# The first three tiles of a fused mixer kernel: loaded together by channel blocks, token rows on another queue

## The diff under test

The first three tiles are loaded from a new input `first_t`, laid out by partition, channel block, tile, token, so that one transfer brings one or two channel blocks of all three tiles. Five parts (blocks 0, 1, 2-3, 4-5, 6-7) of `w_kif` and of the tiles alternate on SyncE's queue. Their raw form lies across the first three raw buffers. TensorE goes through the parts channel block by channel block, three tiles in each. `lo_set` rises by three once all parts are split. The eight norm columns of the small input come on ScalarE's queue, the rest of it after the parts. The token rows are issued by ScalarE, from job 0 on, and squared by the table `ROW_AT`. 17 warm-ups instead of 18.

```diff
-WARM_UP = 18
+WARM_UP = 17
-FIRST_PARTS = [("w", 0), ("a", 0), ("w", 1), ("w", 2), ("a", 1), ("w", 3), ("a", 2), ("b", 0), ("w", 4), ("w", 5), ("w", 6), ("w", 7),
-               ("b", 1), ("b", 2)]
+PARTS = [(0, 1), (1, 2), (2, 4), (4, 6), (6, 8)]
+ROW_AT = [2, 3, 4, 5, 6, 7, 8, 9, 9, 10, 11, 11, 12, 13]
...
+        XF = RAW[:, 0:FIRST_TILES, :].rearrange("p t n -> p (t n)").rearrange("p (k t n) -> p k t n", k=KB, t=FIRST_TILES)
...
-                sp.dma_start(SM[:, :], small_in).then_inc(const_in, 16)
-                for part, i in FIRST_PARTS:
-                    if part == "w":
-                        sp.dma_start(WKR[:, i, :], w_kif[i]).then_inc(wk_in[i], 16)
-                    elif part == "a":
-                        sp.dma_start(RAW[:, i, 0:HALF_KB * P], tiles_t[i, :, 0:HALF_KB * P]).then_inc(half_in[i], 16)
-                    else:
-                        sp.dma_start(RAW[:, i, HALF_KB * P:], tiles_t[i, :, HALF_KB * P:]).then_inc(raw_in[i], 16)
+                for part, (k0, k1) in enumerate(PARTS):
+                    sp.dma_start(WKR[:, k0:k1, :], w_kif[:, k0:k1, :]).then_inc(wk_in[part], 16)
+                    sp.dma_start(XF[:, k0:k1], first_t[:, k0:k1]).then_inc(first_in[part], 16)
+                sp.dma_start(SM[:, KB:], small_in[:, KB:]).then_inc(const_in, 16)
                 load(FIRST_TILES)
                 sp.dma_start(QK[:, :, :], x_own).then_inc(xo_in, 16)
-                load_rows(0)
-                load_rows(1)
                 for j in range(4, NJ):
...
                     load(j)
-                    if 2 <= j - 2 < NPRE:
-                        load_rows(j - 2)
... ScalarE
+                def load_rows(i):
+                    if i >= 2:
+                        act.wait_ge(squared, i - 1)
+                    act.dma_start(ROWS[:, i % 2, :], tiles_r[i]).then_inc(rows_in[i % 2], 16)
...
+                act.dma_start(SM[:, 0:KB], small_in[:, 0:KB]).then_inc(norm_in, 16)
                 act.wait_ge(warm_set, 1)
                 nc.scalar.activation(JUNK[:, 0:1], ones[:, 0:1], ACT.Copy)
+                act.wait_ge(norm_in, 16)
+                for part, (k0, k1) in enumerate(PARTS):
+                    act.wait_ge(wk_in[part], 16)
+                    for k in range(k0, k1):
+                        wk_high(k)
+                    act.wait_ge(first_in[part], 16)
+                    nc.scalar.activation(WH[:, 0:FIRST_TILES, k0:k1], XF[:, k0:k1].rearrange("p k t n -> p t k n"), ACT.Copy).then_inc(first_hi, 1)
                 nc.scalar.activation(GWH[:, :, :], WKR[:, :, NH * DQK:], ACT.Copy).then_inc(gw_hi, 1)
                 for j in range(NJ):
                     hi(j + AHEAD)
...
-                    if j < NPRE:
-                        square_rows(j)
+                    for i in range(NPRE):
+                        if ROW_AT[i] == j + 2 and i < 2:
+                            load_rows(i)
+                        if ROW_AT[i] == j:
+                            square_rows(i)
+                            if i + 2 < NPRE:
+                                load_rows(i + 2)
                     side(j)
                     evacuate(j)
... VectorE
+                for part, (k0, k1) in enumerate(PARTS):
+                    for k in range(k0, k1):
+                        wk_low(k)
+                    dve.wait_ge(first_hi, part + 1)
+                    nc.vector.tensor_tensor(WL[:, 0:FIRST_TILES, k0:k1], XF[:, k0:k1].rearrange("p k t n -> p t k n"),
+                                            WH[:, 0:FIRST_TILES, k0:k1].bitcast(F32), ALU.subtract).then_inc(first_lo, 1)
+                dve.wait_ge(first_lo, len(PARTS))
+                dve.sem_inc(lo_set, FIRST_TILES)
... TensorE
-                    for j, ks in ((0, (0, 1, 2)), (1, (0, 1, 2)), (0, (3,)), (1, (3,)), (2, (0, 1, 2, 3)),
-                                  (0, (4, 5, 6, 7)), (1, (4, 5, 6, 7)), (2, (4, 5, 6, 7))):
-                        pe.wait_ge(half_lo if ks[0] < HALF_KB else lo_set, j + 1)
-                        for k in ks:
-                            pe.wait_ge(wk_lo, k + 1)
+                    for part, (k0, k1) in enumerate(PARTS):
+                        pe.wait_ge(first_lo, part + 1)
+                        pe.wait_ge(wk_lo, k1)
+                        for k, j in [(k, j) for k in range(k0, k1) for j in range(FIRST_TILES)]:
                             last = keys(j, k)
```

More of the change, by code:

```diff
@@ L81 @@
 H0 = S0 + 11
-WARM_UP = 18
+WARM_UP = 17
 FIRST_TILES = 3
-HALF_KB = KB // 2
-FIRST_PARTS = [("w", 0), ("a", 0), ("w", 1), ("w", 2), ("a", 1), ("w", 3), ("a", 2), ("b", 0), ("w", 4), ("w", 5), ("w", 6), ("w", 7),
-               ("b", 1), ("b", 2)]
+PARTS = [(0, 1), (1, 2), (2, 4), (4, 6), (6, 8)]
+ROW_AT = [2, 3, 4, 5, 6, 7, 8, 9, 9, 10, 11, 11, 12, 13]
 FIRST_OUT = 2
@@ L95 @@
 AHEAD = NHL - 1
-assert V0 % 2 == 0
+assert V0 % 2 == 0 and len(ROW_AT) == NPRE
 SMALL = dict(norm=KB, head_norm=KB, final=KB, conv=CW * KB, b_if=2 * NH, m=NH, n=NH, conv_state=2 * KB,
@@ L135, in link, with build @@
         self.eng.wait_ge(self.sem, self.n)
-def build(nc, blocks, w_kif, tiles_t, tiles_r, x_own, small_in, state_c, y_out, ys_out, c_out, m_out, conv_out, cs_out, ns_out, ms_out, v_row):
+def build(nc, blocks, w_kif, first_t, tiles_t, tiles_r, x_own, small_in, state_c, y_out, ys_out, c_out, m_out, conv_out, cs_out, ns_out, ms_out, v_row):
     top, first = ExitStack(), ExitStack()
@@ L215, in build @@
         rows_in = [sem("rows_in0"), sem("rows_in1")]
-        wk_in = [sem(f"wk_in{j}") for j in range(KB)]
+        wk_in = [sem(f"wk_in{j}") for j in range(len(PARTS))]
+        norm_in = sem("norm_in")
         const_in, xo_in, xr_in, cd_in, out_done = (sem(n) for n in ("const_in", "xo_in", "xr_in", "cd_in", "out_done"))
@@ L241, in build @@
         gw_hi, gw_lo, og_mm, gt_set = sem("gate_w_hi"), sem("gate_w_lo"), sem("own_gates_mm"), sem("own_gates_rows")
-        half_in = [sem(f"half_in{j}") for j in range(FIRST_TILES)]
-        half_hi, half_lo = sem("half_hi"), sem("half_lo")
+        first_in = [sem(f"first_in{j}") for j in range(len(PARTS))]
+        first_hi, first_lo = sem("first_hi"), sem("first_lo")
         z_done, warm_set, rx_log, y_scaled, yr_set, y_last, ymean_set, y_turned, yact_set, ytail_set = (
@@ L392, in hi @@
                         return
-                    act.wait_ge(raw_in[j % NR], 16 * (j // NR + 1))
+                    act.wait_ge(raw_in[j % NR], 16 * (j // NR + (j % NR == FIRST_TILES)))
                     if j >= NHL:
@@ L399, in wk_high @@
                 def wk_high(k):
-                    act.wait_ge(wk_in[k], 16)
                     nc.scalar.activation(WKH[:, k, :], WKR[:, k, :], ACT.Copy, scale=small("norm", k)).then_inc(wk_hi, 1)
+                def load_rows(i):
+                    if i >= 2:
+                        act.wait_ge(squared, i - 1)
+                    act.dma_start(ROWS[:, i % 2, :], tiles_r[i]).then_inc(rows_in[i % 2], 16)
                 def square_rows(i):
@@ L578, in lo @@
                         return
-                    dve.wait_ge(hi_set, j + 1)
+                    dve.wait_ge(hi_set, j + 1 - FIRST_TILES)
                     high = WH[:, j % NHL].bitcast(F32)
@@ L873, in mix_low @@
                     nc.vector.tensor_tensor(mixL[:, i], TM[:, i], mixH[:, i].bitcast(F32), ALU.subtract).then_inc(mix_lo, 1)
[L875 to L886, removed]
+                dve.wait_ge(norm_in, 16)
+                for part, (k0, k1) in enumerate(PARTS):
[6 more added lines that the diff above has]
+                dve.sem_inc(lo_set, FIRST_TILES)
                 dve.wait_ge(gw_hi, 1)
                 nc.vector.tensor_tensor(GWL[:, :, :], WKR[:, :, NH * DQK:], GWH[:, :, :].bitcast(F32), ALU.subtract).then_inc(gw_lo, 1)
+                dve.wait_ge(const_in, 16)
                 nc.vector.tensor_scalar(cwh[:, :], small("conv"), 0.5, None, ALU.mult)
@@ L1195, in out @@
         return nc.dram_tensor(name, list(shape), F32, kind="ExternalOutput").ap()
-    build(nc, inp("blocks", len(BLOCKS), P, D), inp("w_kif", KB, P, KIF), inp("tiles_t", NPRE, P, D), inp("tiles_r", NPRE, P, D),
+    build(nc, inp("blocks", len(BLOCKS), P, D), inp("w_kif", P, KB, KIF), inp("first_t", P, KB, FIRST_TILES, P),
+          inp("tiles_t", NPRE, P, D), inp("tiles_r", NPRE, P, D),
           inp("x_own", P, KB, NX), inp("small_in", P, NSMALL), inp("state_c", P, NH, DHV),
@@ L1218 @@
     blocks = np.ascontiguousarray(np.stack([block(*b) for b in BLOCKS]))
-    w_kif = np.ascontiguousarray(np.concatenate([w_in[:, COL["k"]:COL["k"] + NH * DQK], w_in[:, COL["i"]:COL["i"] + 2 * NH]], 1).reshape(KB, P, KIF))
+    w_kif = np.ascontiguousarray(np.concatenate([w_in[:, COL["k"]:COL["k"] + NH * DQK], w_in[:, COL["i"]:COL["i"] + 2 * NH]], 1).reshape(KB, P, KIF).transpose(1, 0, 2))
     cols = lambda v: v.reshape(-1, P).T
@@ L1238 @@
                      pad_keep=everywhere(np.where(padded, np.float32(0), np.float32(1))), suffix=suffix)
```

(5 more changed lines are left out.)

## The program it belongs to

```python
xn = rmsnorm(x, norm_w)                       # x: 2048 tokens x 1024 channels, and 8 single tokens
proj = xn @ w_in                              # q, k, v, i, f, o, z, b, c, x, zc, gm, gc
C_new = f_end * C + einsum(w_end, v, k)       # matrix memory, carried over all tokens before
h = (q against C, and the causal part) / normaliser
y_m = (head_norm(h) * sigmoid(o) * silu(z)) @ w_proj_m
y_c = (silu(z_c) * b * conv(c * x)) @ w_proj_c
out = x + (sigmoid(gm) * y_m + sigmoid(gc) * y_c) @ w_out
```

## Baseline

| | before |
|---|---|
| time, median | 519.73 us |
| the profiled execution: its time, its span | 519.67 us, 518.1 us |
| TensorE busy | 506.7 us (98%) |
| VectorE, ScalarE busy | 295.6 us, 234.2 us |
| granted TensorE clock in all stretches read | 1.00 |
| moved by DMA | 84.75 MB, mean 164 GB/s |

### One profiled run, no edit

The page is one execution under the profiler, slowest core; times in us unless marked ns, Lnnn a source line. Parts: engine busy times, 40 slices in busy tenths (PEclk is TensorE's granted clock), DMA queues, the critical chain, the costliest instruction groups (busy, mean ns, idle before and its releaser), DMA issues.

```text
span 518.1 us, 10616 instructions; the slowest of 8 cores (516.7 to 518.1 us)
## 1 busy us (share of the span) xinstructions
PE 506.7 (98%) x3859; PEld 488.4 (94%) x3859; DVE 295.6 (57%) x495; ACT 234.2 (45%) x378; POOL 48.2 (9%) x46
## 2 busy tenths in 40 slices
PE   7989999999999999999999999999999999999994
PEld 7989999999998888889999999999999999999994
DVE  3623742355899454261246766876778454657642
ACT  4455663344452332353433455545454446334451
POOL 2050000200045312000000000000010000000031
PEclk9999999999999999999999999999999999999998
DMA  7967676354363333323226654664557565575552
GB/s 192 316 200 254 229 243 206 111 165 138 117 204 125 120 123 95 108 82 105 100 81 205 204 149 137 183 181 129 160 167 208 166 194 169 197 247 163 165 124 81
DMA packets 24678, 84.75 MB, mean 164 GB/s; under 512 B 3252, under 2 KB 3380, under 8 KB 24372
## 3 DMA queue, kind: packets, MB, share of 16 engines
q1 hardware_dynamic: 24340, 83.03, 52.0%
q0 software_dynamic: 144, 0.52, 0.6%
q10 hardware_dynamic: 144, 0.52, 0.3%
HBM read 81.95 MB, written 2.13 MB: 162 GB/s over the span
## 4 chain that ended last, share of the span: by engine, by line
PE 93%; DMA 3%; SPq 2%; issue 0%; DVE 0%; POOL 0%; ACT 0%; DVEq 0%; ACTq 0%; POOLq 0%
PE bank L971 58%; PE bank L959 15%; PE bank L935 12%; DMA token_rows<-tiles_r 3%; PE bank L983 2%; SPq L291 1%; PE bank L1073 1%; PE bank L1072 1%; PE bank L1071 1%; PE bank L1008 1%; SPq L295 0%; PE bank L1044 0%; PE bank L1053 0%; PE bank L1117 0%; PE bank L1077 0%
## 5 line engine op out<-in xcount | busy, mean ns | idle before, releaser
L585 DVE TENSOR_TENSOR operand_lo<-operand_raw,operand_hi 128x1024 fp32r<-128x1024 f32 x115 | 140.8, 1225 | 123.7 <-ACT operand_hi L397 119.3
L971 PE MATMUL bank<-xn_hi,operand_hi 128*128 128x258 f32 (+1 forms) x640 | 183.8, 287 | 0.0
L971 PE MATMUL bank<-xn_hi,operand_lo 128*128 128x258 f32 (+1 forms) x640 | 181.0, 283 | 0.0
L971 PE MATMUL bank<-xn_lo,operand_hi 128*128 128x258 f32 (+1 forms) x640 | 180.2, 282 | 0.0
L397 ACT ACTIVATE operand_hi<-operand_raw 128x1024 fp32r<-128x1024 f32 x115 | 121.1, 1054 | 55.2 <-PE bank L971 25.4
L971 PEld LDWEIGHTS bank<-xn_hi,operand_hi 128*128 128x128 f32 x640 | 120.6, 188 | 0.8 <-issue 0.2
L971 PEld LDWEIGHTS bank<-xn_lo,operand_hi 128*128 128x128 f32 x640 | 120.6, 189 | 0.3
L971 PEld LDWEIGHTS bank<-xn_hi,operand_lo 128*128 128x128 f32 x640 | 120.2, 188 | 0.0
L935 PE MATMUL bank<-wk_hi,operand_hi 128*128 128x260 f32 x224 | 63.7, 285 | 3.0 <-ACT k_prefix L434 1.7
L935 PE MATMUL bank<-wk_hi,operand_lo 128*128 128x260 f32 x224 | 63.3, 283 | 0.0
L935 PE MATMUL bank<-wk_lo,operand_hi 128*128 128x260 f32 x224 | 63.2, 282 | 0.0
(11 more groups left out here) (254 smaller groups left out, 581.8 us busy)
## 6 DMA issues: line engine op xcount, KB each, us to landing
operand_raw<-blocks SPq DMA_DIRECT2D x104, 512.0 KB, 3.8
token_rows<-tiles_r SPq DMA_DIRECT2D x14, 512.0 KB, 4.9
operand_raw<-tiles_r SPq DMA_DIRECT2D x14, 512.0 KB, 3.8
operand_raw<-tiles_t SPq DMA_DIRECT2D x11, 512.0 KB, 6.2
k_prefix<-w_kif SPq DMA_DIRECT2D x8, 260.0 KB, 7.7
q_and_k<-x_own SPq DMA_DIRECT2D x2, 1040.0 KB, 11.1
operand_raw<-tiles_t SPq DMA_DIRECT2D x6, 256.0 KB, 8.3
c_out<-C_state SPq DMA_DIRECT2D x1, 514.0 KB
```

What stands on the lines that cost most here:

```text
L585: ins = nc.vector.tensor_tensor(WL[:, j % NHL], operand(j), high, ALU.subtract)
L971: last = nc.tensor.matmul(row_of(b, n), w[:, s, k, :], x[:, k, c0:c0 + n], start=(k == 0 and m == 0), stop=(k == KB - 1 and m == 2))
```

## A guess before measuring

TensorE bounds the kernel from 28.65 us on, so the opening's gain passes to the end: tile 3 starts at 8.0 + 17.4 + 1.5 = 26.9 us, 1.75 us won, giving 518.0 us, range 516.7 to 519.4.

## Timing with the edit

Run time stayed within half a per cent, up by 0.2%.

The changed kernel took 520.51 us (median of 20 executions, 520.07 to 522.58), the kernel before 519.42 us (20 executions, 519.01 to 520.17). The ratio is 1.002, with a 95% interval of 1.0013 to 1.0028: slower by about 1.1 us.

What follows compares the result with a forecast made beforehand.

Steps and rivals of the forecast that it cites:

- An earlier first matmul: Opening: a smaller first part, 0.46 MB against 0.62 MB, brings the first real matmul at 8.0 us, 0.8 us sooner.
- The stop ahead of tile 3 goes: Ahead of tile 3: squaring token rows two tiles later empties tile 0's banks as it ends, removing a 1.73 us stop.
- One warm-up less costs nothing: Before the first real matmul: dropping one warm-up is free, as TensorE waited 0.90 us after the warm-ups.
- TensorE idles 1.0 to 2.0 us before blocks 2 and 3: Opening: blocks 2-3 land at 11.5 to 12.4 us, split takes 1.8 us more; TensorE finished blocks 0-1 at 12.3 us.
- The matmuls without stops take 17.4 us: First three tiles: their matmuls without stops take 17.4 us, so tile 3 starts at 26.9 us against 28.65 us.
- The way to slower: tile 4 fetched too late: Tiles 4 to 6, fetched near 21 us: tile 4 landing after 30 us stops TensorE some 3 us more, giving 521 us.

## Afterwards

### Why the prediction was wrong

The measured cause: the third part of the new loading order holds two channel blocks, so TensorE waits for it (3.63 us idle on the slowest profiled core, and a stop on all eight), and after this wait the granted clock falls to 0.50 on five of the eight cores. With that part cut into its two blocks the kernel took 518.29 us instead of 520.51 us, and with the part left alone and the stops filled by short matmuls 519.65 us. The kernel before takes 519.42 us.

I forecast 518.0 us, from 516.7 to 519.4 us; it came out at 520.51 us.

- *An earlier first matmul, at 8.0 us against 8.77 us.* Right, and more than that: 6.5 to 8.1 us on the eight cores, 7.25 us on the slowest.
- *The stop ahead of tile 3 goes, since the token rows are squared later.* Right as a mechanism: none of the eight cores stops there after. With the rows alone changed the kernel took 519.02 us, so it was worth about 0.4 us. I had counted the whole 1.73 us. That stop stood on three of eight cores only, and the time is that of the slowest: in the profile before, core 1 had no such stop (its clock had fallen instead) and a span of 518.0 us, against 518.1 us of the slowest.
- *One warm-up less costs nothing.* Nothing in the runs speaks against it, but it was not tried by itself.
- *TensorE idles 1.0 to 2.0 us before blocks 2 and 3.* This step failed first. I forecast the wait where it came, but sized it too small: on the slowest core it was 3.63 us, 3.11 us on another and 1.1 to 2.6 us on the other six. I took the landing of the last bytes of the part (11.5 to 12.4 us) and 1.8 us behind it, which is what the split of the tokens alone takes (0.83 and 0.96 us). The split of two blocks of weights stood in the chain too: from ScalarE's start on them to the first matmul it was 3.4 to 4.2 us on all eight cores. Seven of them began on the weights between 10.6 and 11.9 us; on the slowest they landed only at 12.6 us. By then that core had moved 133 x 5 + 237 x 5 + 246 x 2.6 GB/s x us = 2.5 MB, while what the part's weights needed in order was 1.46 MB: most of the rest can only be of transfers behind them. It is not the size of the part that makes this lag: with the part cut into its two blocks 2.06 MB had been moved on core 3 when 1.19 MB had landed, at 11.23 us. Why landings run so far behind the bytes moved stays open. A shorter stop ahead of block 1, 0.2 to 1.2 us on five cores and 0.55 us on the slowest, stood in no term of the forecast.
- *The matmuls without stops take 17.4 us.* This step failed too, and it is the one I did not see at all: I held the clock at 1.00 behind a stop that I had forecast myself. On the slowest core 27 matmuls came 0.216 us apart instead of 0.120 us, which is 2.6 us. The profile of the kernel before had a warning that the forecast left out. Its core 1 stopped for 1.77 us before 8.79 us and for 0.72 us before 10.47 us. In the window from 10 to 15 us it then got through 25 matmuls at a granted clock of 0.66 (busy us of TensorE, its weight loads, VectorE, ScalarE, GpSimd, then clock, DMA share, GB/s):

```profile
10.00:15.00 5.00, 4.53 (x25) 4.56 (x26) 3.47 (x6) 3.12 (x6) 0.00 (x0) 0.66 0.96 244
```

- *The way to slower: tile 4 fetched too late.* Not what happened: no core of the profile after stops for tile 3 or 4. With the two-block part cut, so that the first tiles ended sooner, TensorE did stop ahead of tile 4, for 1.51 us on one core and 0.46 us on another.

The account, slowest profiled core after against slowest before, up to tile 3: the start 1.52 us earlier; two stops each, by the distances between starts less 0.12 us, 0.55 + 3.80 us instead of 0.56 + 1.89 us, so 1.90 us more; the lower clock 2.6 us. That makes 3.0 us later, against 3.09 us measured. The median execution lost 1.1 us, as its slowest core usually lost less: the slowest core's span was 518.5 to 519.5 us in 18 of the 20 executions, not 521.0 us.

How the loss divides in the medians: filling the stops gave back 0.86 us, which is the clock, and at least that, as the filling itself delayed the slowest core of its profile by over 1 us; cutting the part gave back 2.22 us, which is the clock and most of the wait. With the new parts alone, and the token rows as before, the kernel took 521.01 us, 1.6 us more than the kernel before. That the moved rows bring the 0.5 us between this and 520.51 us is not shown: the two sets of executions overlap almost wholly (520.07 to 522.38 and 520.07 to 522.58 us).

Whether a given core falls is not settled by the length of the stop. In one execution core 0 stopped for 2.46 us and stayed at 1.00, and core 4, which had also stopped for 1.05 us before block 1, stopped for 2.08 us and fell. The Trainium skill, page "TensorE: Matmul & The Clock Gate", Part 1, says that the monitor behind the clock runs free of the kernel's start, so the same kernel changes speed at different matmuls from run to run. The runs fit that: in the 20 executions of the changed kernel the slowest core, with its low mean clock, was now core 0, now 1, 2, 3, 4, 5 or 7. They do not tell it from the data coming at different times on each core, which differs too. Either way the time takes the worst of eight cores.

### What to carry to other kernels

When loads are cut by need, the size of the first part that TensorE can run dry on can matter more than the bytes ahead of it, as here: count from the landing of its first input, through every split that waits on the whole part, to the first matmul. Where an estimate holds a stop of a microsecond or more, look at the granted clock behind such a stop on any core of the trace, and price the matmuls after it at both spacings. On a kernel timed by its slowest core, a stop that some cores do not have is worth only the distance to the next slowest core.

### What the runs showed of the hardware

- A core at clock 0.50 counts as busy as one at 1.00; only the count of matmuls in a window (36 against 44 in 5 us), or their spacing, tells.
- Matmuls with no use but to keep TensorE working made a kernel faster, 519.65 us against 520.51 us, although they brought no data sooner and on the slowest profiled core ran on past the moment at which the data was ready (14.24 us) up to the first real matmul at 15.66 us.
- The last transfer counted is not the last moved: 2.5 MB had been moved when 1.46 MB of the order had fully landed. In the kernel before the same sum at 12.79 us was 2.4 MB moved for 1.94 MB landed.
- A granted clock of 0.81 also occurs: with the token rows alone changed, two cores had it from 36 to 40 us, with matmuls 0.133 us apart instead of 0.120 us and no stop of TensorE ahead of it.
- The split of 128 x 1024 on VectorE took 2.34 us at 30.55 us in the run with the part cut, against 1.23 us as a rule, while GpSimd was adding up squares from 29.33 us on. On that core TensorE then stopped for 0.46 us ahead of the matmul at 33.43 us. On core 5 of the same run the split took 3.12 us at 29.71 us, also beside GpSimd, and the stop was 1.51 us. No run isolated this.
